# Two token groups through all stages, half of the fetched expert rows read ahead, and expert products on rounded operands

**Trace summary.** The page is one execution under the profiler, slowest core; times in us unless marked ns, Lnnn a source line. Parts: engine busy times, 40 slices in busy tenths (PEclk is TensorE's granted clock), DMA queues, the critical chain, the costliest instruction groups (busy, mean ns, idle before and its releaser), DMA issues.

```text
span 2692.5 us, 28081 instructions
## 1 busy us (share of the span) xinstructions
PE 2078.7 (77%) x9401; PEld 1643.5 (61%) x9401; DVE 1467.3 (54%) x3498; ACT 588.0 (22%) x1209; POOL 455.7 (17%) x325
## 2 busy tenths in 40 slices
PE   7998995888899913366477869898878887888875
PEld 3455563877649713355366657777667676677664
DVE  3003335311132999898355646676576665666566
ACT  1114223100101116694011111111112111221111
POOL 0000000111000000000222313333333232234230
PEclk9997686555599966668798989999889899899987
DMA  5100020332303200203999999999999999999994
GB/s 181 70 18 1 1 67 1 112 100 71 141 14 118 86 16 1 110 13 163 290 268 266 260 257 293 313 316 298 289 283 286 283 296 294 317 306 297 279 275 111
DMA packets 115692, 481.62 MB, mean 179 GB/s; under 512 B 13505, under 2 KB 46962, under 8 KB 83922
## 3 DMA queue, kind: packets, MB, share of 16 engines
q0 software_dynamic: 35840, 244.34, 33.2%
q1 hardware_dynamic: 79778, 236.37, 27.3%
HBM read 453.61 MB, written 27.06 MB: 179 GB/s over the span
## 4 chain that ended last, share of the span: by engine, by line
DMA 39%; PE 35%; DVE 14%; ACT 7%; issue 3%; SPq 1%; DVEq 0%; POOL 0%; ACTq 0%; POOLq 0%
DMA hi<-eu 34%; PE ps L799 5%; PE ps L470 4%; PE ps L835 3%; PE ps L827 3%; PE ps L769 3%; DVE ul L1474 2%; DMA gates<-hi 2%; PE ps L729 2%; ACT hi L1047 2%; ACT hi L874 2%; DVE hi L1564 2%; PE ps L557 2%; ACT uh L874 1%; PE ps L556 1%
## 5 line engine op out<-in xcount | busy, mean ns | idle before, releaser
L1142 POOL DMA_INDIRECT hi<-euv,lo x256 | 420.9, 1644 | 1548.0 <-DVE lo L1579 864.2
L835 PE MATMUL ps<-hi 128*128 128x336 f32 (+2 forms) x2304 | 603.5, 416 | 44.0 <-DVE hi L1588 43.8
L835 PEld LDWEIGHTS ps<-hi 128*128 128x128 f32 x2304 | 421.9, 190 | 216.3 <-DVE hi L1588 47.5
L827 PE MATMUL ps<-xh,uh 128*128 128x336 f32 x1024 | 361.3, 353 | 232.7 <-DVE ul L1474 191.8
L1474 DVE TENSOR_TENSOR ul<-hi,uh 128x1024 fp32r<-128x1024 f32 x128 | 156.2, 1221 | 492.2 <-ACT uh L874 492.0
L827 PEld LDWEIGHTS ps<-xh,uh 128*128 128x128 f32 x1024 | 211.7, 207 | 240.5 <-DVE ul L1474 165.6
L827 PE MATMUL ps<-xl,uh 128*128 128x336 f32 x1024 | 344.8, 337 | 0.0
L827 PE MATMUL ps<-xh,ul 128*128 128x336 f32 x1024 | 342.7, 335 | 0.0
L1564 DVE CUSTOM_DVE_ANT_0 hi<-hi 112x1024 f32<-112x1024 f32 x256 | 306.4, 1232 | 43.4 <-DMA hi<-euv,lo 43.2
L874 ACT ACTIVATE uh<-hi 128x1024 fp32r<-128x1024 f32 x128 | 135.1, 1057 | 825.9 <-DMA hi<-eu 825.7
L874 ACT ACTIVATE hi<-ps 128x512 f32<-128x512 f32 (+12 forms) x301 | 174.6, 599 | 315.1 <-PE ps L799 110.7
(11 more groups left out here) (267 smaller groups left out, 2236.8 us busy)
## 6 DMA issues: line engine op xcount, KB each, us to landing
hi<-eu SPq DMA_DIRECT2D x128, 512.0 KB, 15.6
hi<-ev SPq DMA_DIRECT2D x128, 512.0 KB, 16.6
hi<-gates SPq DMA_DIRECT2D x64, 336.0 KB, 22.2
gates<-hi SPq DMA_DIRECT2D x3, 6272.0 KB, 20.1
hi<-w_pq SPq DMA_DIRECT2D x8, 2048.0 KB, 7.7
hi<-w_in SPq DMA_DIRECT2D x5, 2048.0 KB, 8.0
hi<-cache SPq DMA_DIRECT2D x64, 144.0 KB, 2.7
hi<-cache POOLq DMA_DIRECT2D x64, 144.0 KB, 2.9
```

The source lines that it names most:

```text
L827: last = nc.tensor.matmul(ps[:, 7, 0:GW[1]], a[p][:, k * 128:(k + 1) * 128], b[:, k, :], start=(k == 0 and b is xh and a is uh), stop=(k = ...
L835: last = nc.tensor.matmul(ps[:, bank, col:col + m], vb[q][:, d * 128:(d + 1) * 128], hd[q % 2][:, t0:t0 + m], start=(first and col == 0), ...
L1142: nc.gpsimd.indirect_dma_start(ring[n % RING].rearrange("p a d -> p (a d)"), None, euv, bass.IndirectOffsetOnAxis(idxs[:, i, k:k + 1], 0)) ...
```

**Old kernel.**

| what | value |
|---|---|
| median of 3 runs | 2724.01 us (2717.64 to 2726.57) |
| the profiled execution's span | 2692.5 us |
| TensorE, VectorE, ScalarE busy | 2078.7, 1467.3, 588.0 us |
| stages before the last write of gates has landed (chain) | up to about 1292 us |
| stream of the experts (chain: experts' transfers) | from about 1297 us on |
| read from memory, written | 453.61 MB, 27.06 MB |
| share of `eu` transfers in the chain that ended last | 34% |

**Reference program.**

```python
# 528 prompt tokens (16 meta + 512) and 32 sample tokens (8 sequences x 4)
h = layer_norm(x)
z = h @ w_in                              # latent queries and keys, mLSTM q, k, v, gates
o_lat = mla_attend(...)                   # 8 heads; the samples read 16 pages of 128 keys each
state, h_ml = mlstm_chunk(...)            # 4 heads
h = layer_norm(ALPHA * h + concat(o_lat @ w_uv, norm(h_ml) * og) @ w_o)
q = (h @ w_pq).reshape(n, 8, 2, 128)
sv, si = top_k(einsum(q, sub_keys), 16)   # 128 keys in each half
cv, ci = top_k(sv[0][:, None] + sv[1][None, :], 16)
experts = e1 * 128 + e2                   # 16 of 16384 experts, for each of 8 heads
g = softmax(cv)
act = gelu(expert_u[experts] @ h)         # 1024 wide, f32
y = layer_norm(ALPHA * h + sum((g * act) * expert_v[experts]))
```

**Patch.** Tiles are 80, 128, 96, 128 and 128 rows now. Tiles 0 and 1 (208 tokens) go through all stages up to the choice of experts, then tiles 2 to 4 (352 tokens) go through the same stages. Between the steps of the second group VectorE makes the dot products of the first group's fetched u rows, in a ring of 6. Tile 0's 64 remaining prompt tokens are laid twice on the 128 partitions, four heads each, so its rows take 64 fetches and not 128. The fetch of u and of v is split: u rows (4 KB) ahead, v rows during the stream. The down product is split into three fp32r products too, with tokens as its rows. The candidates of the second top-k are 64 and not 256. Attention stops at the diagonal, and the mLSTM carries its state from tile to tile. Both one-hot factors of the gates are made on VectorE. Cached pages have 3 buffers, before 4.

```diff
-TR = 112
+R = (80, 128, 96, 128, 128)
+T = (0, 80, 208, 304, 432)
-GW = (2 * TR, 3 * TR)
+GW = (208, 352)
+FSETS = (NF, SLOTS)          # 64 and 128 fetches
+RING = 6
+U_BEFORE = (108,)
+U_SAMPLE = 5
@@ tensor
-            def down(q, n_h, n_v, first, last_block):
-                for d, t0, m, bank, col in PIECES:
-                    last = nc.tensor.matmul(ps[:, bank, col:col + m], vb[q][:, d * 128:(d + 1) * 128], hd[q % 2][:, t0:t0 + m], ...)
+            def down(p, n_h, first, final):
+                pe.wait_ge(s["hl_done"], n_h)
+                pe.wait_ge(s["vl_done"], n_h)
+                for i in GROUPS[1]:
+                    for a, b in ((hh, vh), (hh, vl), (hl, vh)):
+                        for half in range(2):
+                            last = nc.tensor.matmul(ps[0:R[i], 2 * slot(i) + half, :], a[p][:, local(i)],
+                                                    b[p][:, half * 512:(half + 1) * 512], ...)
+            projection(0), queries(0), attention(0), ml_tile, mixed(0)
+            output(0)
+            expert_queries(0)
+            ... the same calls for group 1, with old_states(), new_states(), sample_attention()
+            gate_products()
@@ gpsimd
-            pool.wait_ge(s["gs_a"], 16 * ND)
-            pool.wait_ge(s["gs_b"], 16 * ND)
-            for n in range(2 * SLOTS):
-                nc.gpsimd.indirect_dma_start(ring[n % RING].rearrange("p a d -> p (a d)"), None, euv, ...)
+            u_fetches(0, U_BEFORE[0] + RING)
+            pool.wait_ge(s["sst_done"], SB + 1)
+            load_pages(0)
+            load_pages(1)
+            pool.wait_ge(s["out_cs"], 32)
+            load_pages(2)
+            for b in range(SB):
+                u_fetches(at + RING, at + U_SAMPLE + RING)
+                if b + 3 < SB:
+                    pool.wait_ge(s["sm_o"], b + 1)
+                    load_pages(b + 3)
+            for b in range(NK):
+                fetch(n, vr, 1, b)
+                if b % 2 == 0:
+                    fetch(n, vr, 0, b // 2)
@@ vector
+            dots(0, 30)
+            rotate_queries(1)
+            sample_queries()
+            forget_gates(1)
+            dots(30, 60)
+            attention(1, 60)          # one dot after each head
+            for i in GROUPS[1]:
+                ml_tile(i)
+                dots(at, at + 8)
+            new_states()
+            for b in range(SB):
+                sm_max(b); sm_diag(b); sm_shift(b); sm_out(b - 1)
+                dots(at, at + U_SAMPLE)
+            output(1)
+            for q0 in range(0, 16, 4):
+                dots(at, at + (NU - at) // (4 - q0 // 4))
+                for i in GROUPS[1]:
+                    best_keys(i, q0)
+            choose(ST)
+            for i in GROUPS[1]:
+                onehots(i)
+                if i + 1 < TI:
+                    choose(i + 1)
+            def onehots(i):
+                    for u in range(4):
+                        ins = v.tensor_scalar(oh2[q % 3][:, u, :], iota, ohT[:, 1, t:t + 1], ohT[:, 2, t:t + 1],
+                                              ALU.is_equal, ALU.mult)
+                    for u in range(4):
+                        ins = v.tensor_scalar(oh1[q % 3][:, u, :], iota, ohT[:, 0, t:t + 1], None, ALU.is_equal)
+            def eight(j, first=False, final=False):
+                for q in range(8):
+                    gated(...)          # activation times gate, 128x352
+                    low_u(...)          # rest of u, 128x1024
+                    low_hidden(...)     # rest of the hidden value, 128x352
+                    low_v(...)          # rest of v, 128x1024
+                    add_rows(j, k, 1, j * 8 + q, ...)
+                    if q % 2 == 0:
+                        add_rows(j, k, 0, j * 4 + q // 2, ...)
```

More of the change, by code:

```diff
@@ L55, with build @@
 VO, V_END = offsets(VECS, C_END)
[L56 to L66, removed]
+HID = 5700
+LNV = HID + TI * D
+FB = LNV + 2 * D
+HTA = FB + 7168
+HTB = HTA + KD * GW[0]
+TT0 = HTB + KD * GW[1]
+BODY = TT0
+Z0 = TT0 + 2 * NT
+WQ = Z0 + TI * Z0W
+ZONE = WQ + 2 * 512 + 2 * 768
+MK0 = ZONE + 2 * GW[1]
+MQ0 = MK0 + MH * GW[1]
+ZK0 = MQ0 + MH * GW[1]
+XB = ZK0 + 3 * 3 * 512
+PQ0 = XB + 2 * KD * 512
+XM0 = PQ0 + 2 * GW[1]
+TS0 = XM0
+SK0 = 53000 - 16 * NK
+assert TS0 + 3592 <= SK0
+def build(nc, x, consts, vecs, lnin, ln1, ln2, wts, w_qb, w_uk, w_uv, sub_keys,
+          eu, ev, ur, vr, cache, pages, ct0, nt0,
           o_y, o_ckv, o_kpe, o_c, o_n, o_m, o_cs, o_ns):
@@ L151, in build @@
[L151 to L163, removed]
@@ L239, in build @@
[L239 to L248, removed]
-        vb = [view(SC + n * D, D) for n in (2, 3, 8, 9)]
@@ new lines, in build @@
+        nst, numT = small(MH, SB), small(MH, NS)
+        tsum = small(PH)
+        pick = small(3, SLOTS)
+        hid = view(HID, TI, D)
+        lnv = view(LNV, 2, D)
+        hT = [view(HTA, KD, GW[0]), view(HTB, KD, GW[1])]
+        olT = [view(HTA, NH, GW[0]), view(HTB, NH, GW[1])]
+        tt = view(TT0, 2, NT)
+        z0 = view(Z0, TI, Z0W)
+        wuk, wuv = view(WQ, 4, 128), view(WQ + 512, NH * VD)
+        WQB = WQ + 1024
+        wqb = view(WQB, 2, 768)
+        cqT = [view(ZONE, 2, GW[g]) for g in range(2)]
@@ new lines, in build, with __init__ @@
+        mkT = [view(MK0, MH, GW[g]) for g in range(2)]
+        mqT = [view(MQ0, MH, GW[g]) for g in range(2)]
+        zk, zv, zo = (view(ZK0 + n * 3 * 512, 3, 512) for n in range(3))
+        wring = view(XB, 2, KD, 512)
+        pqT = view(PQ0, 2, GW[1])
+        xm = [view(XM0, KD, GW[g]) for g in range(2)]
+        skT = view(SK0, 16, NK)
+        class Attention:
+            def __init__(self, at, g):
+                w, n, k = GW[g], len(GROUPS[g]), MASKW[GROUPS[g][-1]]
+                self.qn = view(at, 4, w)
+                self.its = view(at, MH, DH)
+                at += 4 * w
+                self.ct = at
+                self.qr = view(at, 2, w)
+                at += 2 * w
+                self.qrk = view(at, n, NH * ROPE)
+                at += n * NH * ROPE
+                self.ql = view(at, NH, w)
+                at += NH * w
+                self.s = [view(at + m * k, k) for m in range(3)]
+                at += 3 * k
+                m = 128 * (GROUPS[g][-1] + 1)
+                self.pt = view(at, 2, m)
+                at += 2 * m
+                self.dg, self.w, self.pm = (view(at + m * 512, 512) for m in range(3))
+                self.h = view(at + 1536, MH, DH)
+                self.vw = view(at + 2048, MH, DH)
+                self.vws = [view(at + 1536 + 512 * m, MH, DH, rows=NS) for m in range(2)]
+                self.kp4 = view(at, n, 4, ROPE)
+                self.junk = view(at + 384, 384)
+                self.rt = view(at + 768, 4, n * 16)
+                self.rq = view(at + 1024, 4, NH, 16)
+                self.qrc = view(at + 1536, NH, 4, ROPE, rows=NS)
+                self.end = at + 2560
@@ new lines, in build @@
+        att = [Attention(FB, 0), Attention(XB, 1)]
+        assert att[0].end <= HTA and att[1].end <= SK0
+        ct = view(att[1].ct, MH * SB, DH)
+        qs = view(WQB, SB, NH * SS)
+        qrz = view(WQB + 256, SB, 4, NH * SS)
+        numi = view(ZONE, MH, DH, rows=NS)
+        CA = PAGES * RECORD
+        cach = [view(at, PAGES, RECORD) for at in (SK0 - CA, MK0, XB)]
+        SA = XB + 1408 + MH * SB * DH
+        SM = MK0 + CA
+        assert SA + 2048 <= SK0 - CA and SM + 4 * NS + 2 * 544 <= ZK0 + 2 * 3 * 512
@@ new lines, in _ @@
+            with sp.Fori(0, NK // 8 - 1) as j:
+                for q in range(8):
+                    refill(j, q)
+            for q in range(0, 4, 2):
+                sp.wait_ge(s["ul_done"], NK - 8 + q + 2)
+                load_u(NK // 2 - 2 + q // 2, q // 2)
+                sp.wait_ge(s["vl_done"], NK - 8 + q + 2)
+                load_v(NK // 2 - 2 + q // 2, q // 2)
+            sp.wait_ge(s["f_done"], 2 * sum(FSETS))
+            sp.wait_ge(s["y_ps"], NK)
+            sp.dma_start(ring[0][0:NF, :], hid[NF:128, 0, :]).then_inc(s["acc_in"], 16)
@@ new lines, in mixed @@
+            def mixed(g):
+                for m in range(4):
+                    for h in (2 * m, 2 * m + 1):
+                        o = 64 * (h % 2)
+                        last = nc.tensor.matmul(ps[o:o + 64, m, 0:GW[g]], wuv[:, h * VD:(h + 1) * VD], olT[g][:, h, :],
+                                                start=True, stop=True)
+                    last.then_inc(s["xm_ps"], 1)
+                for i in GROUPS[g]:
+                    n = slot(i)
+                    pe.wait_ge(s["xm_done"], MB[g] + 1 + n)
+                    pe.wait_ge(s["ml_gated"], i + 1)
+                    for h in range(MH):
+                        last = nc.tensor.transpose(ps[:, n, h * R[i]:(h + 1) * R[i]], zo[0:R[i], n, h * 128:(h + 1) * 128],
+                                                   ident[0:R[i], 0:R[i]])
+                    last.then_inc(s["xm_ps"], 1)
@@ new lines, in output @@
+            def output(g):
```

(267 more changed lines are left out.)

2065 lines of the change are left out of this document (1029 added, 1036 removed).

**Outcome.** New time over old: 0.9395, so faster.

The changed kernel takes 2551.03 us (median of 4 runs, 2548.74 to 2555.88), the kernel before 2720.82 us beside it (2688.89 to 2726.57). The ratio is 0.9395, with a 95% interval of 0.9336 to 0.9453: 6% faster. The forecast was 2565 us. The kernel before scatters by 2 to 3% from one execution to the next (2635 to 2762 us in all its runs here) and the changed kernel by 0.3%, so a difference of less than some 50 us against the kernel before is not read as one.

A forecast was written before the change was run, and what follows sets the result against it. Transfers bound the old stream; TensorE would bound the new one. 2724 us, minus 300 in the stream, plus 150 ahead of it, some 10 less at the end: 2565 us, between 2460 and 2680.

The forecast's parts named there:

- The total: Whole changed kernel: 2724 - 300 + 150, and some 10 us less at the end, 2565 us, between 2460 and 2680.
- The kernel is bound by its transfers: Expert stream before, from about 1300 us: DMA engines full at 296 GB/s, TensorE idle a sixth of the time.
- 258 MB, so 875 us at the old rate: New expert stream: 134 MB experts, 23 MB gates and 101 MB v rows remain, needing 875 us of transfers.
- TensorE will set the stream's pace: New expert stream: TensorE needs 8.0 us a block, 1020 us for 128 blocks, at a clock near 0.97.
- 1045 us against about 1345: Expert stream: changed kernel's time against the time before, claimed to be 300 us less.
- The stream starts 150 us later: Front, up to the stream's start: 150 us longer, so the stream starts near 1450 us.
- the dots: Front: 192 dots at 1.2 us each on VectorE; 60 before second attention and last 44 mostly exposed, about 90 us.
- the one-hots: End of the front: one-hots on VectorE behind everything, 88 groups of four tokens, 172 us.
- two choices: End of the front: two choices of 30 us each between the one-hots.
- Some 70 us more: Front: two passes through the stages' latencies and fewer page buffers cost some 70 us more.
- shorter attention and fewer candidates: Front: with the first group's top-k behind the projections, shorter attention and 64 candidates give back about 150 us.

**Why the prediction was right, and which of its steps was wrong.**

The main cause: before, the expert stream was held to some 10.7 us a block by its transfers, which kept the DMA engines full. The change takes this limit away, and TensorE sets the pace at 8.06 us a block. It takes it away in two ways at once, and in the kernel before either was enough alone: fetches of half the bytes (4 KB a row, still 112 rows) took it from 2677.82 us to 2371.12, and fetches of 128 rows in place of 112, with 14% more fetched bytes and nothing else changed, from 2679.05 us to 2378.16, ratio 0.8888 (0.8821 to 0.8954). The prediction saw the first way and not the second. Each of the two brings more than the whole change (0.9395), because the change pays 194 us ahead of the stream and these edits pay nothing.

- **The total.** Forecast 2565 us, within 2460 to 2680; measured 2551 us. It is closer than its parts: from the last write of gates on, the kernel gained 27 us more than forecast (337, not 310), and ahead of it it lost 44 us more (194, not 150). The two misses cancel in part, and that is luck.
- **"The kernel is bound by its transfers"** before. Right. With more than half of the down product left out in nearly all blocks the kernel before took 2689 us, no less than with it; with the fetched rows cut to half their bytes it took 2371 us.
- **"258 MB, so 875 us at the old rate": the step that failed.** The transfers of the new stream were to need 875 us of full engines at the rate of 296 GB/s. They held the engines for 68% of 1028 us, 699 us. The rate was no ceiling: it belonged to fetches of 112 rows, at 280 GB/s of the engines' time, and the prediction, which did not price the widening of the tiles to 128 rows, had no term for that. With the u rows fetched again during its stream, the changed kernel moved 348 GB/s and took 2553 us, so once fetches have 128 rows, taking the u rows out gains it nothing. The same run with 112 rows a fetch, 12% fewer fetched bytes, took 2703 us, with the engines full at 277 GB/s. The changed kernel with 112 rows and without the u rows was not run; its 88 MB of v rows at 259 to 272 GB/s and 157 MB of experts and gates at 277 to 319 make 820 to 910 us of the engines, an estimate, and TensorE would still bind. So there are two ways to the same TensorE bound, and the prediction saw the dearer one; its error did not reach the total because neither figure, 875 or 699 us, is above TensorE's.
- **"TensorE will set the stream's pace"**, 8.0 us a block, 1020 us, kept at a clock near 0.97. Right: 8.06 us, 1028 us, granted clock 1.00, and VectorE 64% busy. With one f32 down product in place of the three fp32r ones the kernel took 2675 us, 124 us more: 5.15 us against 4.12 to 4.18 in each of 128 blocks. One figure was not scaled as said: 0.154 us for 336 columns makes 0.235 us for 512 and not 0.228; measured were 0.229 to 0.232.
- **"1045 us against about 1345"**. Measured by the chain from the last write of gates to the end, 1063.6 against 1400.6 us, 337 less and not 300 with 10 at the end.
- **"The stream starts 150 us later"**. It was 194 us. As written, the terms do not give 150: 90 for the dots, 172 for the one-hots, 60 for two choices and 70 for latencies, less 150, make 242 us, and what one-hots cost the kernel before (114.7 us of VectorE) is not subtracted. So 150 was not worked out, and that 194 lies near it is no proof of the terms. The dots ahead of the stream were put at 90 us of VectorE. With dots over 16 elements the kernel took 2503 us, 48 less, and with 64 bytes a row as well 2469 us, 34 less again; what issuing and landing the transfers cost apart from their bytes stays open. The one-hots, put at 172 us, were busy 172.9 us, almost without a gap.
- **"Some 70 us more" for two passes and fewer page buffers.** Too low. The cached attention of the samples alone went from 185 us (530 to 715 us before) to 278 us (745 to 1023 us after), 93 us. It is not the dots that stand in it: a sequence takes 37.0 to 37.6 us with the dots whole, with dots over 16 elements and with 64 bytes a row as well, and 26.0 us in the kernel before. With 3 page buffers a load starts only when the sequence three earlier is done, and with 4 it waited for the one four earlier; ScalarE waits 133.9 us for cached pages there, before 104.6; and the chain now holds a sequence's scores, 6.67 us, beside its weighted sum, where before it held the sum alone. That the missing buffer is the reason is likely, but no run put it back. Nor did a run price shorter attention and fewer candidates (forecast to give back 150 us).

The Trainium skill, "DMA: Bandwidth & Descriptors", section "The descriptor swizzle", says that in a transfer to 128 partitions each of the 16 engines writes partitions of one memory port. A fetch of 112 rows can't be laid out in that way in full, which would suit 280 against 411 GB/s. No run here shows the ports, so this stays a reading and not a finding. The section "Rules for kernel authors" of that page of the Trainium skill asks for 128 partitions and at least 1 MiB for the highest rate. On the partitions the runs agree: 403 GB/s with fetches of 128 rows of 8 KB (1 MiB) against 296 with 112. The size matters less here: 128 rows of 4 KB, half of that, still went at 385 GB/s of the engines' time.

**What to carry to other kernels.**

A DMA share of 1.0 says that the engines are full, not that the bytes are at their limit, and not even that the transfers bind: with fetches of 128 rows the share was 1.01 while TensorE was busy for 498 of 500 us. Divide the bytes of each queue by its share of the time before planning to move fewer of them, and ask why one queue's figure is low. Where rows are tiled to fit a token count (5 x 112), try first to widen the transfers alone to 128 partitions with rows that nobody reads; here it was an edit of two views and valid indices for the 16 rows more, worth 11%. A rearrangement that frees a bound resource has to be priced with what it puts ahead: this one paid 194 us ahead of the stream, and the kernel before with wider fetches alone is 170 us faster than it.

**What the runs showed of the hardware that was not expected.**

- Indirect transfers by their rows, as bytes over the time that their packets hold the engines: 112 rows of 8 KB 280 GB/s, 112 rows of 4 KB 272 (half rows, 55.98 MB in 41.2% of 500 us) and 259, 128 rows of 4 KB 371 and 385, 128 rows of 8 KB 411. The number of rows counts most, their length less. Only 112 and 128 were tried; what 96 or 120 would do is open.
- Slow fetches make their neighbours slow: the streamed experts and gates, all over 128 partitions, the experts in 512 KB transfers, held the engines at 311 GB/s beside 112-row fetches of 8 KB, at 319 beside 112-row fetches of 4 KB, and at 381 beside 128-row ones in the same kernel. In the changed kernel, in 1 MB transfers, it was 277 beside 112-row fetches and 357 beside 128-row ones.
- Over 1028 us of nearly unbroken matmuls TensorE's granted clock was 1.00, the higher level of 2.4 GHz; in the cached attention, where it was busy for 167 of 278 us with pauses in every sequence, it stayed at 0.50, that is 1.2 GHz, throughout.
